# Plain transposes of the probabilities, the sum of the two softmax components behind the loop, and two key pages turned ahead in an attention loop

**Profile.** How to read it: one execution, slowest core, us unless ns; L and a number is a source line. 1 busy time by engine, 2 the same in 40 slices (tenths; PEclk the granted TensorE clock), 3 DMA queues, 4 the chain that set the end, 5 groups by cost and what they waited for, 6 DMA issues and landing times.

```text
span 1414.5 us, 21479 instructions
## 1 busy us (share of the span) xinstructions
PE 1246.5 (88%) x7451; PEld 642.7 (45%) x7452; DVE 483.2 (34%) x1047; ACT 350.0 (25%) x761; POOL 90.0 (6%) x155
## 2 busy tenths in 40 slices
PE   7998888889779999999789994899887999989875
PEld 3445666666443333333255452556553333333332
DVE  1013434543452111111272685554253111111154
ACT  1113333433211112112132132455411111211111
POOL 1000000000100000000240332000100000000010
PEclk9999989998888999999999996899997999999988
DMA  9864876884745989999775010344843979999841
GB/s 347 337 234 163 324 287 263 329 324 153 264 178 219 377 316 402 401 400 401 273 236 185 26 55 30 117 119 154 302 181 145 391 298 401 401 406 403 298 125 38
DMA packets 144224, 364.30 MB, mean 258 GB/s; under 512 B 14832, under 2 KB 31248, under 8 KB 138784
## 3 DMA queue, kind: packets, MB, share of 16 engines
q1 hardware_dynamic: 134128, 327.74, 62.2%
q0 software_dynamic: 7344, 26.83, 5.4%
q10 hardware_dynamic: 2688, 8.91, 1.6%
HBM read 341.48 MB, written 21.97 MB: 257 GB/s over the span
## 4 chain that ended last, share of the span: by engine, by line
PE 70%; DVE 9%; SPq 9%; DMA 5%; issue 4%; ACT 2%; POOL 0%; DVEq 0%; ACTq 0%; POOLq 0%
PE PS L973 11%; SPq L420 8%; PE PS L700 6%; PE PS L994 6%; PE PS L1171 5%; PE PS L1128 5%; PE PS L886 5%; PE PS L917 5%; PE PS L783 3%; DMA ring<-in_moe_w_up 3%; PE PS L836 2%; PE PS L825 2%; PE PS L796 2%; PE PS L735 2%; PE PS L682 2%
## 5 line engine op out<-in xcount | busy, mean ns | idle before, releaser
L973 PE MATMUL PS<-ring,QKV 128*64 128x512 f32 (+1 forms) x512 | 227.9, 593 | 22.1 <-DMA ring<-in_moe_w_up 18.3
L976 PE MATMUL PS<-ring,QKV 128*64 128x512 f32 (+1 forms) x512 | 228.0, 594 | 0.0
L1428 ACT ACTIVATE QKV<-PS 128x512 f32<-128x512 f32 (+4 forms) x180 | 95.1, 528 | 375.6 <-PE PS L994 106.1
L973 PEld LDWEIGHTS PS<-ring,QKV 128*64 128x64 f32 (+1 forms) x512 | 70.4, 140 | 164.9 <-issue 157.4
L994 PE MATMUL PS<-ring,QKV 128*64 128x512 f32 (+1 forms) x512 | 123.8, 598 | 0.2
L917 PE MATMUL PS<-X,QKV 128*64 128x512 f32 x432 | 104.5, 619 | 3.1 <-DVE QKV L2115 3.1
L2124 DVE TENSOR_TENSOR QKV<-QKV,PS 64x512 f32<-64x512 f32 (+1 forms) x32 | 21.7, 680 | 229.3 <-ACT QKV L1578 229.3
L1428 ACT ACTIVATE KP<-PS 128x512 f32<-128x512 f32 (+1 forms) x112 | 64.4, 580 | 113.4 <-PE PS L783 83.1
L700 PE MATMUL PS<-ring,XT 128*128 128x512 f32 (+1 forms) x320 | 87.7, 489 | 0.0
L2129 DVE COPY QKV<-PS 64x512 f32<-64x512 f32 (+1 forms) x32 | 22.2, 693 | 186.4 <-PE PS L994 186.4
L1428 ACT ACTIVATE XT<-PS 128x512 f32<-128x512 f32 (+4 forms) x136 | 55.1, 443 | 112.2 <-PE PS L667 56.6
(11 more groups left out here) (315 smaller groups left out, 1486.5 us busy)
## 6 DMA issues: line engine op xcount, KB each, us to landing
ring<-in_moe_w_gate SPq DMA_DIRECT2D x64, 1024.0 KB, 14.3
ring<-in_moe_w_up SPq DMA_DIRECT2D x64, 1024.0 KB, 14.5
ring<-in_moe_w_down SPq DMA_DIRECT2D x32, 2048.0 KB, 15.6
ring<-in_cache_a_k SPq DMA_DIRECT2D x64, 512.0 KB, 6.8
ring<-in_cache_a_v SPq DMA_DIRECT2D x64, 512.0 KB, 7.5
ring<-in_a_w_in SPq DMA_DIRECT2D x5, 2048.0 KB, 24.1
places<-OR POOLq DMA_DIRECT2D x8, 1024.0 KB, 17.0
ring<-in_ple_gate_w SPq DMA_DIRECT2D x4, 2048.0 KB, 16.6
```

The lines of the kernel that those rows point to most:

```text
L973: ins = pe.matmul(PS[0:m, 0, :], XE[:, k, 0:m], wg[:, k, :], start=(k == 0), stop=(k == KD - 1))
L976: ins = pe.matmul(PS[p1:p1 + m, 1, :], XE[:, k, 0:m], wu[:, k, :], start=(k == 0), stop=(k == KD - 1))
L1428: ins = act.activation(dst, src, ACT.Copy) if scale is None else \
```

**Old kernel.**

| | before |
|---|---|
| time, median of 3 runs | 1415.9 us |
| the profiled execution: its time, its span | 1416.22 us, 1414.5 us |
| PE busy in the span | 1246.5 us (88%) |
| DVE / ACT busy in the span | 483.2 us / 350.0 us |
| mean DMA rate over the span | 258 GB/s |
| stretch 236 to 264 us (one loop batch): PE busy | 24.34 of 28.00 us |
| the same stretch: DVE, ACT busy | 13.32 us, 10.55 us |
| the same stretch: granted clock, DMA share | 0.97, 0.80 |

**Task.**

```python
def _diff_attention(q, k, v, lam, q_pos):          # H_A = 8 heads, 2 components of HD_A = 64
    ...
        s = jnp.einsum('bqhcd,bkhcd->bhcqk', bq, k).astype(F32) * (HD_A ** -0.5)
        p = jax.nn.softmax(jnp.where(mask, s, -jnp.inf), axis=-1)
        a = p[:, :, 0] - lam * p[:, :, 1]
        return jnp.einsum('bhqk,bkhe->bqhe', a.astype(v.dtype), v)
...
    of = o.astype(F32)
    of = of * lax.rsqrt(jnp.mean(of * of, axis=-1, keepdims=True) + RMS_EPS) * subln.astype(F32) * (1.0 - lam_init)
    y = of.astype(x.dtype).reshape(b, n, H_A * 2 * HD_A) @ w_out
```

**Change tried.** Within the batch, the probabilities are turned by plain transposes, which wait for the exponentials and no longer for FOLD; FOLD is gone. The scale by 1/sum (and -lambda) goes into the copy of PV's output to OR, and the two components are added after the loop by four matmuls with the constant matrix `fold`; the squares and the norm behind them read PSUM. Pages 0 and 1 of batch b+1 are turned in batch b, between the last prompt stage and the turning of the probabilities. Their copies stand on ACT behind the copies of the turned probabilities, and on DVE ahead of the reciprocal of the sums. The last batch turns two pages that nobody reads. The turned probabilities go to PSUM banks 7, 4, 5 in place of 7, 0, 1.

```diff
--- before.py
+++ after.py
@@ -56,7 +56,7 @@
 NEG, PICKED = -2e38, -3e38
 EXPERT_USED = (3, 3, 4)
 EXPERT_DMAS = (2, 2, 1)
-AT_BANK = (7, 0, 1)
+AT_BANK = (7, 4, 5)
 AT_BANK_B = (0, 1, 4)
 
 TURNED = ({"tokens": 0, "keys": 6, "outputs": 12, "router": 16, "gate": 22},
@@ -139,7 +139,7 @@
 
 PER_LAYER = {
     "at#_mm": 3 * DB, "at#_evac": 3 * DB, "exp_done#": DB + 1, "row_max#": DB, "pv#_mm": DB,
-    "score#_mm": 9 * DB + 1, "page_turn#_mm": 16 * DB, "o#_evac": DB + 1, "page_turn#_evac": 8 * DB + 2,
+    "score#_mm": 9 * DB + 1, "page_turn#_mm": 16 * DB + 4, "o#_evac": DB + 1, "page_turn#_evac": 8 * DB + 4,
     "tile0_moved#": 32, "tile1_moved#": 32, "tile2_moved#": 32,
     "qkv_mm#": 18, "qkv_evac#": 18, "turn#_mm": 28, "turn#_evac": 28, "rotated#": 3, "out_mm#": 6, "out_evac#": 6,
     "ple_mm#": 6, "experts_used#": 3 * NE + 1, "pq#_mm": 8, "pq#_evac": 8, "pq#_zero": 1, "ps#_mm": 16, "pmask#": 16,
@@ -291,7 +291,6 @@
         RELU = SPARE[:, 1600:2624]
         TURN_A, TURN_B = SPARE[:, 2624:2944], SPARE[:, 2944:3264]
         QCUR = SM[:, :, 0:256].rearrange("p u (h r) -> p u h r", h=HA)
-        FOLD = SM[:, :, 256:384]
         SMF = SM[:, :, :].rearrange("p u n -> p (u n)")
         GATE_MSG = SM[:, :, :]
         OB = SMF.rearrange("p (b u d) -> p b u d", b=DB, u=2)
@@ -407,6 +406,9 @@
                 pages(i * 2 + 1, 1, False)
 
             sp.wait_ge(*at("page_turn0_mm", 16 * DB))
+            for j in range(2):
+                sp.sem_inc(k_landed[j], 16)
+            sp.wait_ge(*at("page_turn0_mm", 16 * DB + 4))
             for j in range(2):
                 columns(("a_out", j), a_w_out[0], 512 * j, 512 * j + 512, False)
             sp.wait_ge(*at("pv0_mm", DB))
@@ -800,7 +802,7 @@
             def batch_a(b, par, i):
                 stages = prompt_stages(0, b)
                 for j in range(NPAGE + 1):
-                    if j < NPAGE:
+                    if 2 <= j < NPAGE:
                         page_turn(b, j)
                     if j >= 1:
                         page_scores(b, par, j - 1)
@@ -815,15 +817,16 @@
                 ins.then_inc(S("score0_mm"), 1)
                 stages[5]()
                 stages[6]()
+                for j in range(2):
+                    page_turn(b + 1, j)
                 pe.wait_ge(*at("po0", b * 2 + 2))
-                pe.wait_ge(*at("fold_ready", b + 1))
+                pe.wait_ge(*at("exp_done0", b + 2))
                 for u in range(3):
 
                     for j in range(4 * u, min(4 * u + 4, 9)):
                         keys = min(128, NK - 128 * j)
                         c0 = (j % 4) * 128
-                        ins = pe.matmul(PS[0:keys, AT_BANK[u], c0:c0 + 128], PR[:, 128 * j:128 * j + keys],
-                                        FOLD[:, par, :], start=True, stop=True)
+                        ins = pe.transpose(PS[0:keys, AT_BANK[u], c0:c0 + 128], PR[:, 128 * j:128 * j + keys], ident)
                     ins.then_inc(S("at0_mm"), 1)
                 pe.wait_ge(v_landed[par], i * 128 + 128)
                 for j in range(NPAGE + 1):
@@ -838,13 +841,19 @@
                 ins.then_inc(S("pv0_mm"), 1)
 
             pe.sem_inc(S("score0_mm"), 1)
+            for j in range(2):
+                page_turn(0, j)
             with pe.Fori(0, DB // 2) as i:
                 batch_a(i * 2, 0, i)
                 batch_a(i * 2 + 1, 1, i)
 
 
-            pe.wait_ge(*at("page_turn0_evac", 8 * DB + 2))
-            pe.wait_ge(*at("kt_evac_dve", 8 * DB + 2))
+            for u in range(4):
+                pe.wait_ge(*at("o0_evac", DB + 1 if u >= 2 else 2 * u + 3))
+                pe.matmul(PS[:, 4 + u, :], cst("fold"), OR[:, 512 * u:512 * u + 512], start=True, stop=True)\
+                  .then_inc(S("folded_mm"), 1)
+            pe.wait_ge(*at("page_turn0_evac", 8 * DB + 4))
+            pe.wait_ge(*at("kt_evac_dve", 8 * DB + 4))
             transposed(0, "outputs", lambda t, k: QKV[:, t, 128 * k:128 * k + 128],
                        lambda t: pe.wait_ge(*at("or_normed", t + 1)), (0, 1))
             for u in range(4):
@@ -1201,7 +1210,7 @@
 
             def kidx_turn(r):
                 if r < 2:
-                    pe.wait_ge(k_landed[r], 16 * DB + 16 * 2 * NPAGE)
+                    pe.wait_ge(k_landed[r], 16 * DB + 16 + 16 * 2 * NPAGE)
                 else:
                     pe.wait_ge(*at("kidx_landed", 16 * 4 * NPAGE))
                 kx = KX[r].rearrange("p (j e) -> p j e", j=NPAGE)
@@ -1490,13 +1499,18 @@
             copy_transposed(0, "keys", KT)
             act.wait_ge(*at("sums", 1))
             act.activation(small[:, 4:6], small[:, 6:8], ACT.Exp).then_inc(S("exp_or_root"), 1)
+            def copy_page(b, j):
+
+                act.wait_ge(*at("page_turn0_mm", b * 16 + (2 * j + 1)))
+                act.wait_ge(*at("score0_mm", b * 9 + (max(j - 1, 0) + 1)))
+                copy(KPG[:, j % 2, 0:4, :], PS[:, (2 * j) % 4, :].rearrange("p (k n) -> p k n", k=4), "page_turn0_evac")
+
             def batch_a(b, par):
                 query, exponentials, turned = prompt_stages(0, b)
                 stages = {0: query, 2: lambda: exponentials(0), 3: lambda: (turned(0), exponentials(1))}
                 for j in range(NPAGE):
-                    act.wait_ge(*at("page_turn0_mm", b * 16 + (2 * j + 1)))
-                    act.wait_ge(*at("score0_mm", b * 9 + (max(j - 1, 0) + 1)))
-                    copy(KPG[:, j % 2, 0:4, :], PS[:, (2 * j) % 4, :].rearrange("p (k n) -> p k n", k=4), "page_turn0_evac")
+                    if j >= 2:
+                        copy_page(b, j)
                     if j in stages:
                         stages[j]()
                 turned(1)
@@ -1509,18 +1523,24 @@
                     copy(AT[0:keys, 4 * u:4 * u + m, :],
                          PS[0:keys, AT_BANK[u], 0:128 * m].rearrange("p (j r) -> p j r", j=m),
                          "at0_evac")
+                for j in range(2):
+                    copy_page(b + 1, j)
 
             act.wait_ge(*at("pq0_zero", 1))
             act.sem_inc(S("page_turn0_evac"), 2)
             act.sem_inc(S("exp_done0"), 1)
+            for j in range(2):
+                copy_page(0, j)
             with act.Fori(0, DB // 2) as i:
                 batch_a(i * 2, 0)
                 batch_a(i * 2 + 1, 1)
 
             act.wait_ge(*at("score0_mm", 9 * DB + 1))
+            act.wait_ge(*at("page_turn0_evac", 8 * DB + 4))
+            act.wait_ge(*at("kt_evac_dve", 8 * DB + 4))
             for t in range(4):
-                act.wait_ge(*(at("po0", 16) if t < 2 else at("o0_evac", DB + 1)))
-                act.activation(SQUARES[t], QKV[:, t, 0:D] if t < 2 else OR[:, D * (t - 2):D * (t - 1)], ACT.Square)\
+                act.wait_ge(*(at("po0", 16) if t < 2 else at("folded_mm", 2 * t - 2)))
+                act.activation(SQUARES[t], QKV[:, t, 0:D] if t < 2 else PSF[:, D * t:D * t + D], ACT.Square)\
                    .then_inc(S("exp_or_root"), 1)
             act.wait_ge(*at("sums", 5))
             act.activation(RMS[:, 0:32], RMS[:, 0:32], ACT.Sqrt, bias=cst("eps"), scale=1.0 / 128)\
@@ -1897,6 +1917,13 @@
             ve.memset(QZ, 0.0).then_inc(S("pq0_zero"), 1)
             ve.wait_ge(*at("qb0", 4))
 
+            def copy_page(b, j):
+
+                ve.wait_ge(*at("page_turn0_mm", b * 16 + (2 * j + 2)))
+                ve.wait_ge(*at("score0_mm", b * 9 + (max(j - 1, 0) + 1)))
+                ve.tensor_copy(KPG[:, j % 2, 4:8, :], PS[:, (2 * j + 1) % 4, :].rearrange("p (k n) -> p k n", k=4))\
+                  .then_inc(S("kt_evac_dve"), 1)
+
             def batch_a(b, par):
                 scores, weights, outputs = prompt_stages(0, b)
                 stages = {1: lambda: scores(0), 2: lambda: (weights(0), scores(1)), 3: lambda: weights(1),
@@ -1905,10 +1932,8 @@
                   .then_inc(S("qcur"), 1)
                 ve.tensor_copy(PSM[0], QKV[:, 0:2, bass.ds(b * 128, 128)]).then_inc(S("qchunk"), 1)
                 for j in range(NPAGE):
-                    ve.wait_ge(*at("page_turn0_mm", b * 16 + (2 * j + 2)))
-                    ve.wait_ge(*at("score0_mm", b * 9 + (max(j - 1, 0) + 1)))
-                    ve.tensor_copy(KPG[:, j % 2, 4:8, :], PS[:, (2 * j + 1) % 4, :].rearrange("p (k n) -> p k n", k=4))\
-                      .then_inc(S("kt_evac_dve"), 1)
+                    if j >= 2:
+                        copy_page(b, j)
                     if j in stages:
                         stages[j]()
                 ve.wait_ge(*at("score0_mm", b * 9 + 5))
@@ -1920,17 +1945,20 @@
                 ve.tensor_scalar(NMAX[:, par:par + 1], small[:, 4:5], small[:, 5:6], -SCALE, ALU.max, ALU.mult)\
                   .then_inc(S("row_max0"), 1)
                 outputs(1)
+                for j in range(2):
+                    copy_page(b + 1, j)
                 ve.wait_ge(*at("exp_done0", b + 2))
                 link(ve.reciprocal(RC[:, par:par + 1], SUMS[:, par:par + 1]))
```

(10 more changed lines are left out.)

**Effect.** New time over old: 0.9854, so faster.

The changed kernel takes 1395.59 us, median of four runs (1393.95 to 1396.92). Against the kernel before the ratio is 0.9854, with a 95% interval from 0.9834 to 0.9873, or 20.7 us of 1416 us. The ratio goes by the fast runs, and one run of the kernel before that took 1878.77 us is not in it. The profiled executions have spans of 1392.7 us after and 1414.5 us before. Of this difference of 21.8 us, 1.7 us lie ahead of the loop, in code that was not touched (the first page turn starts at 126.48 us in place of 128.17 us), and 20.0 us between that point and the start of the output projection.

A forecast was written before the change was run, and what follows sets the result against it. The prediction took TensorE's order of work, not memory, as the bound where the change acts. It summed 1415.9 - 4 (overlap) - 8 (clock) + 0.5 (sum behind the loop) = 1404.4 us and predicted 1404.5 us, range 1396 to 1413 us.

The forecast's parts named there:

- The turn of the probabilities: At a batch's end on TensorE: 30.6 us over eight batches, 8 x 2.39 = 19.1 us at full speed.
- The start of the turn: At a batch's end, after two page turns of about 1.05 us each: starts at about the same moment as before.
- The overlap: At the next batch's start: page turns gone, but the query waits for VectorE's copies; 0.5 us a batch, 4 us saved.
- The clock: Probabilities' turn at full clock: 11.5 us can go; 8 us counted, as a 1.1 us batch-start stop may draw low clock.
- The sum behind the loop: Four matmuls after the loop, mostly hidden by an early start and VectorE's four reductions (4.60 us); costs 0.5 us.

**Why the time fell by more than predicted.**

I predicted 1404.5 us and a range down to 1396 us; the kernel took 1395.6 us. The direction was right, and the size was missed by nearly half of the gain.

The main cause of the measured outcome is that the probabilities are turned by plain transposes, with the scale and the component sum (FOLD) taken out of the batch. Without the two early page turns, the changed kernel took 1394.5 us, against 1395.6 us for the whole change and 1416.7 us before: they are not needed for the gain. Two things make it up. Taking FOLD's wait out, with as many instructions as before, gave 1406.7 us: TensorE's stop at the softmax fell from 2.06 to 1.26 us. Turning the blocks by 9 transposes and no longer by 18 instructions (a float32 matmul is two instructions on TensorE) gave the other 12.2 us. This split is rough, since the runs at 1406.7 us lie between 1399.6 and 1412.8 us.

- **The turn of the probabilities.** This is the step that failed. I took "8 x 2.39 = 19.1 us" as what the turn would take at full clock, as if plain transposes were as many instructions as the matmuls with FOLD. They are half: 72 and not 144 in the loop, 9.2 us and not 19.1. The profile before showed it: the page turns, plain transposes, were 8 a page, and the matmuls for 9 blocks were 18. Together with an earlier start (2.29 us and not 2.78 us after the last prompt product began), about 1.5 us a batch lie here at full clock (from that product to the value products, PV, 3.58 us in place of 5.09 us), where I had counted none. Over the seven stretches from one PV to the next that is 10.6 us, more than the whole miss of 8.9 us.
- **What the count is worth by itself.** With the 18 instructions put back and all else as changed, the kernel took 1398.4 us, only 2.8 us more. At full clock they cost 0.91 us a batch, but the clock was full in every stretch of that kernel, which gave 0.63 us back. So the count of instructions that I assumed would still have ended 6.1 us below my forecast: by the earlier start, and by a clock that gave more than the 8 us I had counted (7 x 1.57 = 11.0 us). Among kernels without FOLD's wait, early page turns alone (1406.7 to 1398.4 us) or transposes alone (1406.7 to 1394.5 us) took nearly all that there was; both together took no more.
- **The start of the turn.** I said that it would begin at about the same moment as before, now behind work. It began 0.5 us earlier, since two page turns in the gap take 1.9 us together and end before FOLD had come. This step failed too, by about 4 us over eight batches; it is in the 1.5 us above.
- **The overlap.** I counted 0.5 us a batch for page turns moved out of the next batch's start, because the query would still wait for VectorE's copies. It did, 1.17 to 1.36 us a batch. In the same batch of both kernels at full clock, the start (PV to first page scores) went from 6.68 to 5.87 us, and the rest, up to the last prompt product, from 14.78 to 15.22 us: 0.4 us net, near what I counted. The early pages add nothing to the plain transposes because they exchange one stop for another: without them TensorE stops 1.25 us for the exponentials and 0.27 us for the query, with them 1.28 us for the query.
- **The clock.** I counted 8 us, with a part of the low clock staying at the batch's start. Measured over the seven stretches: 1.57 us a batch lost to the clock before, 0.63 after, so 6.6 us. Size and place were about right: the long instructions stand behind the query's stop (a page turn of 1.69 us, 1.04 us at full clock), and with VectorE's copy of the next query put ahead of its wait for PV, so that this stop falls from 9.8 to 1.0 us over the loop, the clock is at full rate in every stretch and the kernel takes 1383.9 us.
- **The sum behind the loop.** I counted 0.5 us. From PV's end to the output projection 14.41 us became 14.96 us. The size is right, the path was not: I let VectorE's four reductions hide the matmuls, but the matmuls, eight instructions of 3.65 us, now stand in the chain of waits, and the reductions, 4.60 us of it before, do not.

With 1.88 us a batch at full clock and 0.94 us by the clock, the seven stretches give 19.7 us, the first batch and the last PV 0.8 us, and the stages behind the loop take 0.55 us back: 20.0 us. Another 1.7 us of the difference between the two profiled executions arose before the loop began, in unchanged code. I had no term for it, and its cause is open. It may not be chance: the 64 instructions of the first projection took 20.0 us in the three profiled kernels that turn the probabilities by transposes, and 21.9 to 22.1 us in the four that turn them by matmuls. So some of the 12.2 us and of the 2.8 us may lie there.

What stays open: with the matmuls and without early pages the runs spread over 13 us, and only the longest was profiled, with the low clock in every batch. That the shortest had it in fewer batches is likely: its mean granted clock over the whole kernel was 0.956, that of the other three 0.946 to 0.948. No trace shows the batches. The probabilities also went to other PSUM banks, in every kernel run but the one before, so what that alone does was not measured.

**What to carry to other kernels.**

Count instructions on TensorE's rows before pricing a swap: 9 blocks gave 18 records as float32 matmuls and 9 as plain transposes, so a matmul that turns and scales at once pays twice for the turn, and the scale is better put into a copy that happens anyway. Price the clock along with the count: putting the 18 instructions back cost 12.2 us by the medians without the early page turns, and 2.8 us with them. Work moved into a stop saves only if the place that it left does not become the next stop: look for what the following engine waits for there, and move that as well (copying the query ahead was worth 11.7 us on top of the change). Two remedies for one stop are not to be added: the transposes without early pages saved 22.2 us, the early pages alone 11.7 us, and both together 21.1 us.

**What the runs showed of the hardware.**

- A float32 matmul with 128 rows and 128 columns stands in the trace as two instructions, a plain transpose as one; at full clock 18 instructions took 2.31 to 2.39 us and 9 took 1.15 to 1.20 us. The Trainium skill, page "FP8 and Floating Point Precision", section "TensorE Precision Notes", speaks of four passes for a true float32 matmul; the rows show only the two instructions.
- Stops of 1.25 to 2.06 us, once a batch, go with a granted clock under 1.00, but not by their length alone. With the same stop ahead of the query, 9.8 us over the loop in both kernels, three of the seven stretches from one PV to the next were at 0.93 where the 18 matmul instructions had been replaced by 9 transposes, and none where they had not. So the halved count gave 2.8 us where 7.3 us (8 x 0.91) would have been its worth at full clock. The kernel before had the same stop of 2.06 us in each batch, and the 18 instructions behind it took 3.75 to 4.37 us in seven of eight batches and 2.39 us in one. The Trainium skill, page "TensorE: Matmul & The Clock Gate", section "HAM oscillation — how this bites in real kernels", tells of a kernel whose clock falls again at every repeated wait for DMA, a wait longer than the stops here; the clock of the kernel before fell behind shorter ones, and on VectorE's work.
